# Summing the experts' rows: eight rows on TensorE instead of five on TensorE and three on VectorE

## The chip, the cores and the metric

The kernel runs on one core of one Trainium2 chip. The metric is device microseconds of one execution, median of several. Five engines work side by side and meet at semaphores: TensorE (PE; its weight loads are listed as PEld), VectorE (DVE), ScalarE (ACT), GpSimd (POOL) and SyncE (SP), whose queue issues most of the transfers.

## The reference, cut to what matters

A two-layer network on 512 tokens of width 1024 (256 context, 256 latent); layer 1 finishes only the 256 latent ones. Each layer ends with a mixture of experts in which each token takes 8 of 64 experts and one shared expert, and then a residual and a layer norm:

```
gate = ROUTED_SCALE * gate / jnp.sum(gate, -1, keepdims=True)
...
return acc.at[tok].add((hb @ w2[e]) * g[:, None]), None
...
shared = (jax.nn.silu(tf @ sw1) * (tf @ sw3)) @ sw2
return acc[:n_tok] + shared
...
h_lat = layer_norm(DEEPNORM_ALPHA * h_lat + (mod_lat[5] * f_lat...), ln_w[l, 1], ln_b[l, 1])
```

So per token: the sum over 8 experts of gate times row, plus the shared expert's row; times a conditioning gate (`mod`); plus a multiple of the residual; layer norm.

## The kernel before, in words

The program is a sequence of stages; a stage is a block in which every engine has its own instruction stream, and the next block starts when all engines are through. Everything is fp32. For each layer a routing stage chooses the experts, a blocks stage computes one row per token and expert and scatters the rows to DRAM (`y_rows`, eight rows of a token one behind the other), and `expert_residual_stage` adds them up. The change is in this last stage alone. It runs twice: in layer 0 over four tiles of 128 tokens, in layer 1 over two.

SP loads the shared expert's down weights (`sh_down`, 1 MB), then the rows in pairs: one transfer brings two of the eight rows of 128 tokens (1 MB), so four pairs make a tile. The pairs go through a ring of 13 places; layer 0 has 16 pairs, so its last three wait until a place is free. Behind the first pair SP also loads the norm's weights (`ln`).

ACT builds, for each tile and each row that PE is to add, a 128x128 diagonal matrix with that row's gates (`diag`, identity times gate). A matmul with such a diagonal as weights multiplies each token's row by its gate, and PSUM adds it up. PE goes tile by tile: per tile four matmuls of 512 columns for the shared expert (line 1347: two halves of the hidden width by two halves of the output width), then for rows 0 to 4 two matmuls of 512 columns each (line 1354), all into the same two PSUM banks. Each tile has two banks of its own, so PE never waits for a bank.

DVE goes tile by tile in `gather_up(n)`: row 5 times gate (line 1370), rows 6 and 7 times gate added on (line 1372, twice), the two PSUM halves added (line 1377, twice), times the conditioning gate (line 1378), plus the residual (line 1379), the norm's statistics (lines 1381 to 1383). Then `finish(n - 1)` of the tile before (lines 1397 and 1398), and `scale(n)` (lines 1388 and 1389). ACT takes the root (line 1414) and normalizes (line 1416). The last tile's `finish` ends the stage. DVE's order is fixed by the code: while it waits for PE in `gather_up(n)`, `finish(n - 1)` stands behind that wait.

Of the kernel before, what the change touches and what calls it, by code (L numbers as in the profile page):

```python
# [15 lines left out]
P = 128  # L16
D = 1024
# [11 lines left out]
TOPK = 8  # L29
# [37 lines left out]
ALU = mybir.AluOpType  # L67
ACT = mybir.ActivationFunctionType
# [72 lines left out]
def new_sem(g, name):  # L141
    g.n_sems += 1
    sem = g.nc.alloc_semaphore(f"{name}_{g.n_sems}")
    g.sems.append(sem)
    return sem
# [64 lines left out]
def load_expert(eng, slot, pieces):  # L210

    return eng.dma_start(slot.rearrange("p (c x) -> p c x", x=PIECE), pieces.rearrange("c p x -> p c x"))
# [1085 lines left out]
def expert_residual_stage(g, l, tiles, r, y_dram):  # L1298


    nc = g.nc
    nt = len(tiles)
    (ln_loaded, step, rooted, normed, diag_made, rows_used, rows_added) = (new_sem(g, x) for x in (
        "ln_loaded", "ln_step", "ln_root", "ln_normed", "diag_made", "y_rows_used", "y_rows_added"))
    BY_PE = 5
    BY_DVE = TOPK - BY_PE
    PAIRS = TOPK // 2
    RING = 13
    fetched = [new_sem(g, f"y_fetched{s}") for s in range(RING)]
    rows = y_dram.rearrange("(n p j k) d -> n j p k d", p=P, j=PAIRS, k=2)  # L1310
    room = r["w"][:].rearrange("p s c -> p (s c)")
    ring = room[:, 0:RING * 2 * D].rearrange("p (u k d) -> p u k d", k=2, d=D)
    diag = room[:, RING * 2 * D:RING * 2 * D + nt * BY_PE * P].rearrange("p (u c) -> p u c", c=P)
    rest = room[:, RING * 2 * D + nt * BY_PE * P:]
    sh_down, sh_down_loaded = rest[:, 0:2 * D], new_sem(g, "sh_down_loaded")
    ln, z = (rest[:, (2 + 2 * i) * D:(4 + 2 * i) * D].rearrange("p (a d) -> p a d", a=2) for i in range(2))
    with ExitStack() as ctx:
        sb = lambda n, shape: ctx.enter_context(nc.sbuf_tensor(f"xln_{n}{l}", shape, F32))
        stats, mv = sb("stats", [P, 2, 2, 6]), sb("mv", [P, 4, 4])
        marks = {}  # L1320

        def piece(n, k):
            u = n * PAIRS + k // 2
            return u % RING, 16 * (u // RING + 1)

        with nc.Block() as block:
            @block.sync
            def _(sp):
                load_expert(sp, sh_down, g.dram["experts"][l * (EXPERTS + 1), W13 // PIECE:]).then_inc(sh_down_loaded, 16)
                for u in range(nt * PAIRS):  # L1330
                    if u >= RING:
                        n, j = (u - RING) // PAIRS, (u - RING) % PAIRS
                        by_pe = min(2 * j + 2, BY_PE)
                        sp.wait_ge(rows_used, n * BY_PE + by_pe)
                        if 2 * j + 2 > BY_PE:
                            sp.wait_ge(rows_added, n * BY_DVE + 2 * j + 2 - BY_PE)
                    sp.dma_start(ring[:, u % RING], rows[u // PAIRS, u % PAIRS]).then_inc(fetched[u % RING], 16)
                    if u == 0:
                        sp.dma_start(ln, g.dram["ln_rows"][l, 1]).then_inc(ln_loaded, 16)

            @block.tensor
            def _(pe):
                pe.wait_ge(sh_down_loaded, 16)
                for n in range(nt):
                    for m in range(2):
                        for half in range(2):
                            nc.tensor.matmul(g.bank[2 * n + half][:], r["sh_hidden"][m][:, n * P:(n + 1) * P],  # L1347
                                             sh_down[:, m * D + half * 512:m * D + (half + 1) * 512], start=m == 0, stop=False)
                    for k in range(BY_PE):
                        at, count = piece(n, k)  # L1350
                        pe.wait_ge(fetched[at], count)
                        pe.wait_ge(diag_made, n * BY_PE + k + 1)
                        for half in range(2):
                            last = nc.tensor.matmul(g.bank[2 * n + half][:], diag[:, n * BY_PE + k], ring[:, at, k % 2, half * 512:(half + 1) * 512],  # L1354
                                                    start=False, stop=k == BY_PE - 1)
                        last.then_inc(rows_used, 1)

            @block.vector
            def _(dve):
                link = Chain(dve, step)  # L1360

                def gather_up(n):
                    i, zz = tiles[n], z[:, n % 2]
                    v = 1 if i < 2 else 0
                    for k in range(BY_PE, TOPK):
                        at, count = piece(n, k)
                        dve.wait_ge(fetched[at], count)
                        gate, row = r["gate"][:, n, k:k + 1], ring[:, at, k % 2]
                        if k == BY_PE:
                            nc.vector.tensor_scalar(zz, row, gate, None, ALU.mult).then_inc(rows_added, 1)  # L1370
                        else:
                            nc.vector.scalar_tensor_tensor(zz, row, gate, zz, ALU.mult, ALU.add).then_inc(rows_added, 1)
                        dve.wait_ge(rows_added, n * BY_DVE + k - BY_PE + 1)
                    dve.wait_ge(rows_used, (n + 1) * BY_PE)
                    for half in range(2):
                        cols = slice(half * 512, (half + 1) * 512)
                        link(nc.vector.tensor_tensor(zz[:, cols], zz[:, cols], g.bank[2 * n + half][:], ALU.add))  # L1377
                    link(nc.vector.tensor_tensor(zz, zz, g.mod_row[:, v], ALU.mult))  # L1378
                    link(nc.vector.scalar_tensor_tensor(zz, g.h[:, i], ALPHA, zz, ALU.mult, ALU.add))  # L1379
                    for half in range(2):  # L1380
                        link(nc.vector.bn_stats(stats[:, n % 2, half], zz[:, half * 512:(half + 1) * 512]))  # L1381
                    link(nc.vector.bn_aggr(mv[:, n, 0:2], stats[:, n % 2]))  # L1382
                    link(nc.vector.tensor_scalar(mv[:, n, 2:3], mv[:, n, 1:2], EPS, None, ALU.add))  # L1383
                    marks["var", n] = link.n

                def scale(n):
                    dve.wait_ge(rooted, n + 1)
                    link(nc.vector.reciprocal(mv[:, n, 2:3], mv[:, n, 3:4]))  # L1388
                    link(nc.vector.scalar_tensor_tensor(mv[:, n, 3:4], mv[:, n, 0:1], -1.0, mv[:, n, 2:3], ALU.mult, ALU.mult))  # L1389
                    marks["scale", n] = link.n  # L1390

                def finish(n):
                    zz = z[:, n % 2]
                    dve.wait_ge(normed, n + 1)  # L1394
                    if n == 0:
                        dve.wait_ge(ln_loaded, 16)
                    link(nc.vector.tensor_tensor(zz, zz, ln[:, 0], ALU.mult))  # L1397
                    link(nc.vector.tensor_tensor(g.h[:, tiles[n]], zz, ln[:, 1], ALU.add))  # L1398

                for n in range(nt):  # L1400
                    gather_up(n)
                    if n:
                        finish(n - 1)
                    scale(n)
                finish(nt - 1)

            @block.scalar
            def _(act):
                for n in range(nt):
                    for k in range(BY_PE):  # L1410
                        nc.scalar.activation(diag[:, n * BY_PE + k], g.ident, ACT.Copy, scale=r["gate"][:, n, k:k + 1]).then_inc(diag_made, 1)
                for n in range(nt):
                    act.wait_ge(step, marks["var", n])
                    nc.scalar.activation(mv[:, n, 3:4], mv[:, n, 2:3], ACT.Sqrt).then_inc(rooted, 1)
                    act.wait_ge(step, marks["scale", n])
                    nc.scalar.activation(z[:, n % 2], z[:, n % 2], ACT.Identity, bias=mv[:, n, 3:4], scale=mv[:, n, 2:3]).then_inc(normed, 1)  # L1416
# [1064 lines left out]
```

## Time and profile before

| what | value |
|---|---|
| median of 3 runs | 2253.8 us (2253.52 to 2259.19) |
| the profiled execution: time / span | 2257.79 us / 2256.0 us |
| PE busy | 1924.1 us (85%) |
| DVE busy | 847.4 us (38%) |
| POOL busy | 655.2 us (29%) |
| ACT busy | 287.6 us (13%) |
| mean granted TensorE clock | 0.928 |
| the stage in layer 0 | from 1219.0 us to 1287.6 us of the span |
| the stage in layer 1 | from 2206.9 us to 2251.1 us of the span |

The profiled execution's time is the span from its first to its last instruction and 1.79 us around it. Shares are of the whole span; the two calls of the changed stage are about 5% of it, so the table says little of them. The times inside these two stretches do.

### The profile page before, as it was taken

What the parts mean: (1) busy time and instruction counts of PE and PEld (TensorE: products, weight loads), DVE (VectorE), ACT (ScalarE), POOL (GpSimd) and SP (SyncE); (2) the same over time, 40 slices, a digit from 0 to 9 for tenths busy, and PEclk for the clock granted to TensorE, in tenths of its full rate; (3) what the DMA queues carried; (4) which work ended last, traced back from release to release, by engine and by line L of the source; (5) the groups of instructions that cost most, each with busy time, mean ns of one, the idle gap of its engine ahead of it and who ended that gap; (6) DMA issues with size and microseconds to landing.
All of it is one profiled execution on the core that took longest, in us unless ns stands there. A gap on an engine that the chain in (4) does not pass through costs nothing. (4 is left out here: it accounts for less than half of the span.)

```text
span 2256.0 us, 31768 instructions
## 1 busy us (share of the span) xinstructions
PE 1924.1 (85%) x10720; PEld 984.6 (44%) x10721; DVE 847.4 (38%) x1771; ACT 287.6 (13%) x566; POOL 655.2 (29%) x948
## 2 busy tenths in 40 slices
PE   6999988976799989999996797696689878877894
PEld 2333344734455445555553333244455444443442
DVE  0224458834623223333331737433443222222224
ACT  2123354112000000000001200201100000000001
POOL 1000000000356546666661000000056444434430
PEclk9999999998799999999998899798799999989997
DMA  8655410131489999989993560405369999999935
GB/s 353 259 213 215 170 39 0 68 158 50 194 338 411 412 414 404 388 339 411 388 365 163 231 233 28 186 0 220 130 255 408 413 413 413 413 412 410 408 137 205
DMA packets 99717, 601.65 MB, mean 267 GB/s; under 512 B 23120, under 2 KB 23227, under 8 KB 40188
## 3 DMA queue, kind: packets, MB, share of 16 engines
q1 hardware_dynamic: 64396, 499.67, 54.6%
q0 software_dynamic: 35248, 100.98, 12.1%
q8 instruction: 50, 0.82, 0.1%
q14 instruction: 23, 0.19, 0.0%
HBM read 590.50 MB, written 51.92 MB: 285 GB/s over the span
## 5 line engine op out<-in xcount | busy, mean ns | idle before, releaser
L1737 PE MATMUL bank<-moe_w,blk_xT 128*64 128x256 f32 x5632 | 683.7, 398 | 0.0
L1737 PEld LDWEIGHTS bank<-moe_w,blk_xT 128*64 128x64 f32 x5632 | 406.7, 143 | 219.7 <-issue 33.4
L1748 PE MATMUL bank<-moe_w,xt 128*64 128x512 f32 x1408 | 332.1, 592 | 1.5 <-DVE xt L1825 1.5
L1664 POOL DMA_INDIRECT ada_rows<-v_tokens,blk_gidx x264 | 272.5, 1032 | 140.8 <-issue 135.4
L1813 DVE STREAM_TRANSPOSE blk_xT<-ada_rows 128x512 f32<-128x512 f32 x132 | 94.0, 712 | 454.3 <-PE bank L1737 434.6
L494 PE MATMUL bank<-moe_w,xt 128*128 128x512 f32 x544 | 246.2, 609 | 14.0 <-DMA moe_w<-in_odd_w_in 9.7
L1680 POOL DMA_INDIRECT y_rows<-xt,blk_sidx x176 | 180.0, 1023 | 96.5 <-issue 53.8
L1796 ACT ACTIVATE xt<-bank 128x128 f32<-128x128 f32 x174 | 48.3, 278 | 1057.3 <-PE bank L1737 1057.3
L1832 DVE COPY xt<-bank 128x512 f32<-128x512 f32 x176 | 121.8, 692 | 149.3 <-PE bank L1748 149.3
L494 PEld LDWEIGHTS bank<-moe_w,xt 128*128 128x128 f32 x544 | 104.0, 195 | 150.3 <-issue 138.5
L1748 PEld LDWEIGHTS bank<-moe_w,xt 128*64 128x64 f32 x1408 | 101.1, 137 | 127.4 <-issue 100.5
L1730 PE MATMUL bank<-base,xt 128*128 128x128 f32 x176 | 58.1, 330 | 97.2 <-DMA moe_w<-in_experts 95.1
L1730 PEld LDWEIGHTS bank<-base,xt 128*128 128x128 f32 x176 | 24.5, 139 | 242.3 <-issue 137.0
L490 PE MATMUL bank<-xt,moe_w 128*128 128x512 f32 x256 | 123.6, 633 | 3.2 <-PEq L373 3.2
L1657 POOL COPY blk_gidx<-moe_gather 128x2 uint32 (+1 forms) x176 | 31.7, 182 | 249.2 <-DVE blk_xT L1813 247.4
L1216 PE MATMUL bank<-moe_w 128*128 128x512 f32 x192 | 90.3, 630 | 15.2 <-DMA router_w<-in_router_w 15.2
L1664 POOL DMA_INDIRECT blk_came<-v_tokens,blk_gidx x88 | 90.6, 1030 | 43.6 <-issue 43.6
L1813 DVE STREAM_TRANSPOSE blk_xT<-blk_came 128x512 f32<-128x512 f32 x44 | 31.3, 712 | 138.4 <-PE bank L1737 138.4
L490 PEld LDWEIGHTS bank<-xt,moe_w 128*128 128x128 f32 x256 | 49.5, 201 | 70.1 <-issue 66.7
L1825 DVE COPY xt<-bank 128x128 f32<-128x128 f32 x174 | 49.4, 284 | 76.1 <-PE bank L1730 76.1
L247 POOL DMA_DIRECT2D moe_w<-in_ada_w x20 | 10.6, 531 | 204.4 <-PE bank L260 204.4
L1595 POOL TENSOR_TENSOR moe_w<-moe_w,router_val 128x512 f32<-128x512 f32 x4 | 8.3, 2080 | 198.1 <-DVE moe_w L1522 198.1
(382 smaller groups left out, 1651.6 us busy)
## 6 DMA issues: line engine op xcount, KB each, us to landing
moe_w<-in_experts SPq DMA_DIRECT2D x128, 3072.0 KB, 31.5
moe_w<-in_ada_w POOLq DMA_DIRECT2D x20, 2048.0 KB
moe_w<-y_rows SPq DMA_DIRECT2D x24, 1024.0 KB, 20.2
moe_w<-in_even_w_in SPq DMA_DIRECT2D x8, 2048.0 KB, 8.5
moe_w<-in_odd_w_in SPq DMA_DIRECT2D x7, 2048.0 KB, 12.6
moe_w<-in_ada_w SPq DMA_DIRECT2D x4, 2048.0 KB, 14.5
ada_rows<-v_tokens,blk_gidx POOLq DMA_INDIRECT x264
moe_w<-in_even_w_out SPq DMA_DIRECT2D x1, 4096.0 KB, 13.8
```

What stands on the lines that cost most here:

```text
L490: last = nc.tensor.matmul(g.bank[n % BANKS][:, 0:b - a], w[:, k, j * P:(j + 1) * P], g.xt[:, k, a:b], start=k == 0, stop=k == KT - 1)
L494: last = nc.tensor.matmul(g.bank[n % BANKS][:], g.xt[:, k, i * P:(i + 1) * P], w[:, k, :], start=k == 0, stop=k == KT - 1)
L1216: last = nc.tensor.matmul(g.bank[u % 4][:], g.mix[:, k, i * P:(i + 1) * P], w[:, k, half * 512:(half + 1) * 512], start=k == 0, stop=k == ...
L1664: pool.indirect_dma_start(came[q][:, u], None, v_quarters, bass.IndirectOffsetOnAxis(ap=gidx[q][:, u:u + 1], axis=0), bounds_check=4 * n_t ...
L1680: pool.indirect_dma_start(y_halves, bass.IndirectOffsetOnAxis(ap=sidx[q][:], axis=0), y[:, q], None, bounds_check=2 * TOPK * n_tok - 1, oo ...
L1730: nc.tensor.transpose(g.bank[2][:, 0:P], hidden, g.ident).then_inc(hid_turned, 1)
L1737: last = nc.tensor.matmul(g.bank[1][64 * h:64 * h + 64, 0:HID], xT[:, k], w[:, s, (2 * k + h) * HID:(2 * k + h + 1) * HID], start=k == 0, ...
L1748: last = nc.tensor.matmul(g.bank[3][64 * h:64 * h + 64, :], hT[:, 64 * m:64 * m + 64], w[:, s, at:at + 512], start=m == 0, stop=m == 1)
L1796: nc.scalar.activation(silu, g.bank[1][:, 0:P], ACT.Silu).then_inc(silu_done, 1)
L1813: nc.vector.transpose(xT[:].rearrange("p k (u t) -> p u k t", u=2), came[q].rearrange("p u (k t) -> p u k t", k=KT)).then_inc(xt_ready, 1)
L1825: nc.vector.tensor_copy(hT, g.bank[2][:, 0:P]).then_inc(hid_ready, 1)
L1832: nc.vector.tensor_copy(y[:, q], g.bank[3][:]).then_inc(y_ready, 1)
```

## The change

TensorE adds all eight rows of a token, through eight diagonals per tile in place of five. DVE loses lines 1370 and 1372; the add of the PSUM halves and the multiply by the conditioning gate become one multiply per half that reads PSUM directly. ACT builds 32 diagonals in place of 20 in layer 0 and 16 in place of 10 in layer 1. The diagonals take more room, so the pieces behind them in the same buffer move up. SP's wait for a free ring place now counts PE's rows alone.

```diff
-    BY_PE = 5
-    BY_DVE = TOPK - BY_PE
...
-                        n, j = (u - RING) // PAIRS, (u - RING) % PAIRS
-                        by_pe = min(2 * j + 2, BY_PE)
-                        sp.wait_ge(rows_used, n * BY_PE + by_pe)
-                        if 2 * j + 2 > BY_PE:
-                            sp.wait_ge(rows_added, n * BY_DVE + 2 * j + 2 - BY_PE)
+                        sp.wait_ge(rows_used, 2 * (u - RING + 1))
...
-                    for k in range(BY_PE):
+                    for k in range(TOPK):
                         at, count = piece(n, k)
                         pe.wait_ge(fetched[at], count)
-                        pe.wait_ge(diag_made, n * BY_PE + k + 1)
+                        pe.wait_ge(diag_made, n * TOPK + k + 1)
                         for half in range(2):
-                            last = nc.tensor.matmul(g.bank[2 * n + half][:], diag[:, n * BY_PE + k], ring[:, at, k % 2, half * 512:(half + 1) * 512],
-                                                    start=False, stop=k == BY_PE - 1)
+                            last = nc.tensor.matmul(g.bank[2 * n + half][:], diag[:, n * TOPK + k], ring[:, at, k % 2, half * 512:(half + 1) * 512],
+                                                    start=False, stop=k == TOPK - 1)
                         last.then_inc(rows_used, 1)
...
-                    for k in range(BY_PE, TOPK):
-                        at, count = piece(n, k)
-                        dve.wait_ge(fetched[at], count)
-                        gate, row = r["gate"][:, n, k:k + 1], ring[:, at, k % 2]
-                        if k == BY_PE:
-                            nc.vector.tensor_scalar(zz, row, gate, None, ALU.mult).then_inc(rows_added, 1)
-                        else:
-                            nc.vector.scalar_tensor_tensor(zz, row, gate, zz, ALU.mult, ALU.add).then_inc(rows_added, 1)
-                        dve.wait_ge(rows_added, n * BY_DVE + k - BY_PE + 1)
-                    dve.wait_ge(rows_used, (n + 1) * BY_PE)
+                    dve.wait_ge(rows_used, (n + 1) * TOPK)
                     for half in range(2):
                         cols = slice(half * 512, (half + 1) * 512)
-                        link(nc.vector.tensor_tensor(zz[:, cols], zz[:, cols], g.bank[2 * n + half][:], ALU.add))
-                    link(nc.vector.tensor_tensor(zz, zz, g.mod_row[:, v], ALU.mult))
+                        link(nc.vector.tensor_tensor(zz[:, cols], g.bank[2 * n + half][:], g.mod_row[:, v, cols], ALU.mult))
                     link(nc.vector.scalar_tensor_tensor(zz, g.h[:, i], ALPHA, zz, ALU.mult, ALU.add))
...
-                    for k in range(BY_PE):
-                        nc.scalar.activation(diag[:, n * BY_PE + k], g.ident, ACT.Copy, scale=r["gate"][:, n, k:k + 1]).then_inc(diag_made, 1)
+                    for k in range(TOPK):
+                        nc.scalar.activation(diag[:, n * TOPK + k], g.ident, ACT.Copy, scale=r["gate"][:, n, k:k + 1]).then_inc(diag_made, 1)
```

How the instructions stand on PE at the start of the stage in layer 0, before: the branch into the stage, the first tile's shared-expert matmuls (line 1347) and its ten diagonal matmuls (line 1354), and then the second tile's shared-expert matmuls.

```order
L1341 UNCONDITIONAL_BRANCH
L1347 MATMUL bank<-moe_w,moe_sh_hidden 128x512 x2
L1347 MATMUL bank<-moe_w,xt 128x512 x2
L1354 MATMUL bank<-moe_w 128x512 x10
L1347 MATMUL bank<-moe_w,moe_sh_hidden 128x512 x2
L1347 MATMUL bank<-moe_w,xt 128x512 x2
```

The same place on PE in the changed kernel, where these lines have the numbers 1341 and 1348:

```order
L1335 UNCONDITIONAL_BRANCH
L1341 MATMUL bank<-moe_w,moe_sh_hidden 128x512 x2
L1341 MATMUL bank<-moe_w,xt 128x512 x2
L1348 MATMUL bank<-moe_w 128x512 x16
L1341 MATMUL bank<-moe_w,moe_sh_hidden 128x512 x2
L1341 MATMUL bank<-moe_w,xt 128x512 x2
```

Nothing changes place; each tile has 16 diagonal matmuls in place of 10, 20 matmuls in all in place of 14.

On DVE, the second tile of layer 0 before, from its first row to the end of `scale(1)`; the two rows with lines 1397 and 1398 are `finish(0)`:

```order
L1370 TENSOR_SCALAR moe_w<-moe_w,moe_gate 128x1024
L1372 SCALAR_TENSOR_TENSOR moe_w<-moe_w,moe_gate 128x1024 x2
L1377 TENSOR_TENSOR moe_w<-moe_w,bank 128x512 x2
L1378 TENSOR_TENSOR moe_w<-moe_w,mod_row 128x1024
L1379 SCALAR_TENSOR_TENSOR moe_w<-h,moe_w 128x1024
L1381 BN_STATS xln_stats<-moe_w 128x6 x2
L1382 BN_AGGR xln_mv<-xln_stats 128x2
L1383 TENSOR_SCALAR xln_mv<-xln_mv 128x1
L1397 TENSOR_TENSOR moe_w<-moe_w 128x1024
L1398 TENSOR_TENSOR h<-moe_w 128x1024
L1388 RECIPROCAL xln_mv<-xln_mv 128x1
L1389 SCALAR_TENSOR_TENSOR xln_mv<-xln_mv 128x1
```

The same tile on DVE in the changed kernel:

```order
L1362 TENSOR_TENSOR moe_w<-bank,mod_row 128x512 x2
L1363 SCALAR_TENSOR_TENSOR moe_w<-h,moe_w 128x1024
L1365 BN_STATS xln_stats<-moe_w 128x6 x2
L1366 BN_AGGR xln_mv<-xln_stats 128x2
L1367 TENSOR_SCALAR xln_mv<-xln_mv 128x1
L1381 TENSOR_TENSOR moe_w<-moe_w 128x1024
L1382 TENSOR_TENSOR h<-moe_w 128x1024
L1372 RECIPROCAL xln_mv<-xln_mv 128x1
L1373 SCALAR_TENSOR_TENSOR xln_mv<-xln_mv 128x1
```

Four instructions of 1024 elements are gone, the first instruction of a tile now waits for all eight rows on PE, and the rest keeps its order.

## Rows read from the trace of the kernel before

**Rows 1.** Chain of work that ended last, layer 1: start us, us, what.

```profile
2211.70 6.09 PE bank L1347 x8
2217.79 8.58 PE bank L1354 x20
2226.38 3.43 PE bank L1347 x8
2229.81 8.60 PE bank L1354 x20
...
2238.50 0.70 DVE moe_w L1377
...
2239.94 1.24 DVE moe_w L1378
...
2241.20 1.24 DVE moe_w L1379
...
2249.86 1.22 DVE h L1398
```

**Rows 2.** Timeline of PE, layer 0: start us, us, instruction, count, idle before.

```profile
1228.73 3.60 PE L1354 MATMUL bank<-moe_w 128*128 128x512 f32 x8
1232.71 5.42 PE L1354 MATMUL bank<-moe_w 128*128 128x512 f32 x12 [0.38 <-DMA moe_w<-y_rows]
1237.97 1.88 PE L1347 MATMUL bank<-moe_w,moe_sh_hidden 128*128 128x512 f32 x4
...
1249.98 1.88 PE L1347 MATMUL bank<-moe_w,moe_sh_hidden 128*128 128x512 f32 x4
...
1262.00 1.88 PE L1347 MATMUL bank<-moe_w,moe_sh_hidden 128*128 128x512 f32 x4
...
1265.43 8.75 PE L1354 MATMUL bank<-moe_w 128*128 128x512 f32 x20
1289.26 6.45 PE L384 MATMUL bank<-base,h 128*128 128x128 f32 x32 [15.08 <-PEq L152]
1295.55 3.74 PE L347 MATMUL bank<-base,mods 128*128 128x128 f32 x32
```

**Rows 3.** Timeline of DVE, layer 0, the same columns.

```profile
1235.18 0.75 DVE L1370 TENSOR_SCALAR moe_w<-moe_w,moe_gate 128x1024 f32<-128x1024 f32 x1 [27.19 <-DMA moe_w<-y_rows]
1237.75 2.61 DVE L1372 SCALAR_TENSOR_TENSOR moe_w<-moe_w,moe_gate 128x1024 f32<-128x1024 f32 x2 [1.81 <-DMA moe_w<-y_rows]
...
1262.78 1.41 DVE L1377 TENSOR_TENSOR moe_w<-moe_w,bank 128x512 f32<-128x512 f32 x2
...
1271.54 0.76 DVE L1370 TENSOR_SCALAR moe_w<-moe_w,moe_gate 128x1024 f32<-128x1024 f32 x1
1272.33 2.61 DVE L1372 SCALAR_TENSOR_TENSOR moe_w<-moe_w,moe_gate 128x1024 f32<-128x1024 f32 x2
1274.97 1.41 DVE L1377 TENSOR_TENSOR moe_w<-moe_w,bank 128x512 f32<-128x512 f32 x2
1276.42 1.23 DVE L1378 TENSOR_TENSOR moe_w<-moe_w,mod_row 128x1024 f32<-128x1024 f32 x1
...
1286.34 1.23 DVE L1398 TENSOR_TENSOR h<-moe_w 128x1024 f32<-128x1024 f32 x1
```

**Rows 4.** Windows: stretch, length, busy (count) per engine, PEclk, DMA share, GB/s.

```profile
1266.00:1270.00 4.00, 4.00 (x11) 1.76 (x10) 3.79 (x7) 0.20 (x1) 0.00 (x0) 1.00 0.01 6
...
1278.00:1280.00 2.00, 0.00 (x0) 0.00 (x0) 1.93 (x3) 0.00 (x0) 0.00 (x0) 0.50 0.00 0
```

**Rows 5.** Timeline of SP and ACT in layer 0, of DVE in layer 1.

```profile
1219.04 5.95 ACT L1411 ACTIVATE moe_w<-base,moe_gate 128x128 f32<-128x128 f32 x20 [16.10 <-PEq L1632]
...
1220.34 22.89 SPq L1337 DMA_DIRECT2D moe_w<-y_rows  x15
...
2224.18 2.61 DVE L1372 SCALAR_TENSOR_TENSOR moe_w<-moe_w,moe_gate 128x1024 f32<-128x1024 f32 x2 [1.81 <-DMA moe_w<-y_rows]
```

**Rows 6.** Timeline of PE in the blocks stage of layer 0, the same columns.

```profile
1196.86 1.89 PE L1748 MATMUL bank<-moe_w,xt 128*64 128x512 f32 x8
```

More of the change, by code:

```diff
@@ L1302, in expert_residual_stage @@
     nt = len(tiles)
-    (ln_loaded, step, rooted, normed, diag_made, rows_used, rows_added) = (new_sem(g, x) for x in (
-        "ln_loaded", "ln_step", "ln_root", "ln_normed", "diag_made", "y_rows_used", "y_rows_added"))
-    BY_PE = 5
-    BY_DVE = TOPK - BY_PE
+    (ln_loaded, step, rooted, normed, diag_made, rows_used) = (new_sem(g, x) for x in (
+        "ln_loaded", "ln_step", "ln_root", "ln_normed", "diag_made", "y_rows_used"))
     PAIRS = TOPK // 2
@@ L1312, in expert_residual_stage @@
     ring = room[:, 0:RING * 2 * D].rearrange("p (u k d) -> p u k d", k=2, d=D)
-    diag = room[:, RING * 2 * D:RING * 2 * D + nt * BY_PE * P].rearrange("p (u c) -> p u c", c=P)
-    rest = room[:, RING * 2 * D + nt * BY_PE * P:]
+    diag = room[:, RING * 2 * D:RING * 2 * D + nt * TOPK * P].rearrange("p (u c) -> p u c", c=P)
+    rest = room[:, RING * 2 * D + nt * TOPK * P:]
     sh_down, sh_down_loaded = rest[:, 0:2 * D], new_sem(g, "sh_down_loaded")
```

## The prediction, made before the changed kernel ran

> **What bounds the kernel now.** The whole program's shares say nothing about a stage that takes 5% of the span, so I read the chain of work that ended last, then the timelines of PE and DVE in the two calls of the changed stage, and last the windows, SP and ACT around them.
>
> The chain shows layer 1, since it is the last stage: PE's matmuls follow each other from 2211.70 to 2238.41 without a piece of anything else, and then DVE and ACT have the end alone, to 2251.08 [rows 1]. So layer 1 is PE's time plus a tail of 12.67 us. PE sets the end there, and DVE's gate-and-add instructions are not on the chain at all: they were done while PE still worked on the tile.
>
> In layer 0 two engines run almost level. PE begins its second, third and fourth tile at 1237.97, 1249.98 and 1262.00, 12.02 us apart, with no wait between them [rows 2]. DVE needs 12.19 us for a tile (1262.78 to 1274.97, both the first PSUM add of a tile) [rows 3]. DVE falls behind by a little with each tile and ends at 1287.57, which is 13.39 us after PE's end at 1274.18 [rows 2, 3]. With layer 1's tail of 12.67 it would have ended 0.72 us earlier. That 0.72 us is all that DVE as the slower engine costs now.
>
> **The price of one row on PE.** The code issues 14 matmuls a tile, the trace has 28 records: each fp32 matmul shows as two. From 1237.97 to 1262.00 there are 56 records in 24.03 us, 0.4291 us from start to start [rows 2]. A row is two matmuls, four records, 1.72 us. This was at a granted clock of 1.00, the 2.4 GHz level [rows 4].
>
> One rule would make it cheaper. The Trainium skill (TensorE: Matmul & The Clock Gate, Back-to-back issue gap) gives about 131 ns per matmul of 512 columns in a sustained stream, and N/2.4 plus 2.5 ns for the isolated one, which is 216 ns. The trace's 0.4291 us for a record agrees with neither as it stands; it is about twice the second. By the first, an estimate of the sum below would be 72 x 0.131 - 3.2 = 6 us in place of 27.7. I take the row, since it is this very instruction in this very place.
>
> **The change part by part.**
>
> *Added on PE.* Three rows more per tile, 12 records. Layer 0: 4 tiles, 48 records, 20.60 us. Layer 1: 2 tiles, 24 records, 10.30 us. Nothing hides them. PE's only wait inside the stage after its start is 0.38 us [rows 2], and a tile grows from 28 to 40 records, 17.16 us.
>
> *Removed on DVE.* Per tile 0.79 us for the first product (1271.54 to 1272.33), 2.64 for the other two (1272.33 to 1274.97) and 1.26 for the full-width multiply, the last now folded into the PSUM reads [rows 1, 3]. That is 4.69 us, so DVE needs 7.50 us for a tile. But PE now needs 17.16, so DVE waits nearly 10 us a tile and what it saves is worth only two things: the 0.72 us by which it lagged in layer 0, and what leaves the tail.
>
> *The tail.* After PE's last matmul DVE still has the two PSUM reads, the residual, the statistics, then `finish` of the tile before (it is queued behind the wait for PE, as before), `scale`, and its own `finish` behind ACT's normalization. Only the multiply of line 1378 leaves: 1.26 us (2239.94 to 2241.20) [rows 1]. The tail becomes 11.41 us in both layers.
>
> *The new multiply out of PSUM.* It replaces an add of the same shape, 1.41 us for both halves [rows 3]. Its bounds: as cheap as one full-width multiply, 1.23 us, or twice that, 2.46 [rows 3]. That is -0.2 to +1.05 us a layer. I take 1.41: same engine, shape and PSUM operand.
>
> *ACT's diagonals* cost 5.95 / 20 = 0.30 us each [rows 5]. The 32 end at about 1228.6 in place of 1225; the first tile's eight are ready at 1221.4, while PE needs its first only at 1228.73 [rows 2, 5]. The cover is the load and multiply of the shared expert. Without it ACT would make a row in 0.30 us against PE's 1.72, so it could not hold PE up.
>
> *Arrivals.* PE now needs pair 2 at 1232.71 + 8 x 0.4291 = 1236.14 and pair 3 at 1239.57. Pair 2 landed at 1235.18 and pair 3 at 1237.75, each when DVE's wait for it ended [rows 3]. Pairs come 2.57 us apart, 10.3 a tile, against PE's 17.16, so the margin of 0.96 us only grows. In layer 1 pair 3 landed at 2224.18 [rows 5]; PE needs it at about 2217.8 + 24 x 0.4291 = 2228.1 [rows 1].
>
> *SP's wait.* The last three pairs now wait for two, four and six rows on PE, that is until about 1232.3, 1236.1 and 1239.6. Before, the last of the 15 issues ended at 1243.2 [rows 5]. Nothing but those pairs stands behind the wait. All transfers were through by 1266 [rows 4], and the fourth tile needs its first pair at about 1280.9. It costs nothing; it would only if those transfers slipped by 15 us.
>
> *The next stage* starts on PE 1.69 us after DVE's end (1289.26) [rows 2, 3]. PE idled 15.08 us before it, and will now idle about 13.1. The clock had fallen to 0.50 (1.2 GHz) by the stretch from 1278 to 1280, 4 to 6 us into that idle time [rows 4], so I expect the same slow entry. Its first 32 matmuls of 128 columns took 6.45 us against 3.74 for 32 of the same shape right behind [rows 2]; so the clock can give or take up to 2.7 us there.
>
> **The sum.** Layer 0: PE ends at 1274.18 + 20.60 = 1294.78, DVE at 1306.19, against 1287.57: +18.6 us. Layer 1: +10.30 - 1.26 = +9.0. Together 72 x 0.4291 - 3.24 = **+27.7 us**, 1.2%. The profiled execution would take 2257.79 + 27.7 = 2285.5. It lies 4.0 us above the median of the three runs; on that median the forecast is **2281.5 us**.
>
> **The rivals.**
>
> *Not slower: arrivals bound a tile.* If PE waited for rows anyway, three more rows per tile would fill waits. DVE's savings would then show: 2253.8 - 3.2 = 2250.6 us. The place is line 1354's wait for a pair. For all 72 records to hide, pairs would have to land 17.16 / 4 = 4.29 us apart. To stay within 6.8 us of before (0.3%, about what runs of this kernel can tell from no change), 49 of the 72 would have to hide. For it speaks one wait of 0.38 us in the first tile; against it 2.57 us between pairs and three tiles without any wait [rows 2, 3]. Chance 3%.
>
> *Records overlap, so that added ones are cheap.* Eight records of 512 columns took 1.89 us in the blocks stage, 0.236 each [rows 6]. At that price it is 72 x 0.236 - 3.2 = 13.8, 2267.6 us. But those use 64 weight columns, and the diagonal has 128; 128-column records stand 0.4291 apart in the same accumulation [rows 2]. The Trainium skill's sustained figure above is this rival at its furthest, and the trace gives it no support. The change would come out even only below 3.24 / 72 = 0.045 us a record. Chance 5%.
>
> *Dearer than forecast.* The PSUM multiply at its upper bound in both layers (+2.1), a slower entry of the next stage (+2.7), and runs like the slowest before (+5.4): above 2289 us. Chance 6%.
>
> **How the numbers follow.** The forecast has 86%. Its bounds are 27.7 - 2.7 - 0.4 = 24.6 and 27.7 + 2.7 + 2.1 = 32.5, so 2278.4 to 2286.3 on the median. Up it takes part of the spread of the runs (2253.5 to 2259.2), to 2289. Down I go 3 us towards the overlap rival, to 2275. That leaves under 2 in 10 outside. Slower by over 0.3%: forecast, dearer case and nearly all of the overlap rival, 95%. Within 0.3%: most of the not-slower rival, 3%. Faster: 2%, since even free rows on PE would bring only 3.2 us, 0.14%.
>
> **What would show it.** Right: PE starts its tiles in layer 0 17.2 us apart with records 0.429 apart and no wait on the rows. DVE idles about 10 us before each tile's first PSUM read, released by PE. DVE ends 11.4 us after PE in both layers. The stage in layer 0 is 18.6 us longer, in layer 1 9.0. Wrong: records closer than 0.429, waits of PE for the rows, a tail other than 11.4, or a difference outside the two calls, above all in layer 0's next stage.

## The result, and the profile after

The changed kernel takes 2289.0 us (median of 4 runs, 2283.0 to 2291.8), the kernel before 2256.5 us in the same comparison (4 runs, 2253.5 to 2263.9). The ratio is 1.0126, with a 95% interval of 1.0092 to 1.016: slower by 28.4 us, between 21 and 36. (The two medians themselves lie 32.5 us apart; the ratio is not their quotient.) The forecast was +27.7 us. The profiled execution took 2286.44 us, against 2285.5 forecast for it.

The runs of either kernel spread over 9 to 10 us, so the size is read better from the two stretches that the change touches. I call the length of the stage the time from SP's first transfer in it (the shared expert's down weights) to the end of DVE's last instruction. Before it was 1287.57 - 1219.00 = 68.6 us in layer 0 and 2251.08 - 2206.92 = 44.2 in layer 1.

The chain of work that ended last, in the changed kernel (start us, us, what), answers to [rows 1]:

```profile
2231.69 5.70 PE bank L1341 x8
2237.39 13.73 PE bank L1348 x32
2251.12 3.43 PE bank L1341 x8
2254.55 13.75 PE bank L1348 x32
...
2268.39 0.70 DVE moe_w L1362
...
2269.84 1.23 DVE moe_w L1363
...
2278.50 1.23 DVE h L1382
```

It has the same shape: PE without a break, then the tail alone. A tile's rows are 32 records in place of 20. Line 1378's multiply is gone between the PSUM reads (line 1362) and the residual (line 1363).

The timeline of PE in layer 0 (start us, us, instruction, count, idle before) answers to [rows 2]:

```profile
1225.91 3.41 PE L1341 MATMUL bank<-moe_w,moe_sh_hidden 128*128 128x512 f32 x4 [16.62 <-DMA moe_w<-in_experts]
...
1230.87 3.60 PE L1348 MATMUL bank<-moe_w 128*128 128x512 f32 x8
1234.70 10.57 PE L1348 MATMUL bank<-moe_w 128*128 128x512 f32 x24 [0.23 <-DMA moe_w<-y_rows]
1245.10 1.88 PE L1341 MATMUL bank<-moe_w,moe_sh_hidden 128*128 128x512 f32 x4
...
1262.27 1.88 PE L1341 MATMUL bank<-moe_w,moe_sh_hidden 128*128 128x512 f32 x4
...
1279.44 1.88 PE L1341 MATMUL bank<-moe_w,moe_sh_hidden 128*128 128x512 f32 x4
...
1282.87 13.90 PE L1348 MATMUL bank<-moe_w 128*128 128x512 f32 x32
1309.89 5.75 PE L384 MATMUL bank<-base,h 128*128 128x128 f32 x32 [13.12 <-PEq L152]
```

Tiles begin 17.17 us apart (12.02 before): 34.34 us for 80 records is 0.4293 us each. The only wait for rows is in the first tile, as before. The profile lists 0.23 us of it as idle time; from start to start it is 0.40 us, since the listed end of a matmul lies behind the start of the next (eight records begin within 8 x 0.4291 = 3.43 us and are listed with 3.60).

DVE in layer 0, the start of its second, third and fourth tile and its end, and what ACT did first, answer to [rows 3, 5]; the last fence is the row of the waits that has DVE's sum (us in total, times, longest):

```profile
1262.54 1.42 DVE L1362 TENSOR_TENSOR moe_w<-bank,mod_row 128x512 f32<-128x512 f32 x2 [11.97 <-PE bank L1348]
...
1279.71 1.42 DVE L1362 TENSOR_TENSOR moe_w<-bank,mod_row 128x512 f32<-128x512 f32 x2 [9.69 <-PE bank L1348]
...
1296.87 1.42 DVE L1362 TENSOR_TENSOR moe_w<-bank,mod_row 128x512 f32<-128x512 f32 x2 [9.69 <-PE bank L1348]
...
1306.98 1.23 DVE L1382 TENSOR_TENSOR h<-moe_w 128x1024 f32<-128x1024 f32 x1
```

```profile
1221.08 9.45 ACT L1395 ACTIVATE moe_w<-base,moe_gate 128x128 f32<-128x128 f32 x32 [16.11 <-PEq L1616]
```

```profile
DVE moe_w L1362 <- PE bank L1348: 66.6, 4, 35.3
```

DVE now idles 9.69 us before a tile, released by PE. The multiply out of PSUM takes 1.42 us for both halves, as the add did (1.41). ACT's 32 diagonals take 9.45 us and end at 1230.53, ahead of PE's first row, for which nothing waited.

The stage began at 1221.04 and 2226.86, and ended at 1308.21 and 2279.72: 87.2 us in layer 0, +18.6, and 52.9 in layer 1, +8.7. Together +27.3 us. The rest of the 28.6 us by which the span grew lies where nothing changed: the stage of layer 0 began 2.0 us later, and between the two stages 0.7 us less went by.

### The profile page after: what moved, and what is told of

The parts are those of the page before. It is cut to its first block and busy times, and to the rows that moved or that the text cites. A ratio compares the mean times of both kernels' runs of the same rounds, so it can differ in the third digit from the quotient of the medians.

```text
span 2284.6 us, 31905 instructions
## 1 busy us (share of the span) xinstructions
PE 1956.7 (86%) x10792; PEld 998.5 (44%) x10793; DVE 820.2 (36%) x1747; ACT 292.5 (13%) x584; POOL 653.1 (29%) x948
## 5 line engine op out<-in xcount | busy, mean ns | idle before, releaser
L1216 PE MATMUL bank<-moe_w 128*128 128x512 f32 x192 | 87.9, 616 | 12.9 <-DMA router_w<-in_router_w 12.9
L1348 PE MATMUL bank<-moe_w 128*128 128x512 f32 x192 | 83.6, 593 | 0.2 <-DMA moe_w<-y_rows 0.2
```

What stands on the lines that cost most here:

```text
L1216: last = nc.tensor.matmul(g.bank[u % 4][:], g.mix[:, k, i * P:(i + 1) * P], w[:, k, half * 512:(half + 1) * 512], start=k == 0, stop=k == ...
```

## The experiments

All are read by the length of the stage in one profiled execution each, since single executions spread too much elsewhere. Layer 0 and layer 1, us:

| kernel | measured | my theory | before it ran, the rival |
|---|---|---|---|
| before | 68.6, 44.2 | | |
| changed | 87.2, 52.9 | 87.2, 53.2 | |
| changed, five rows only | 67.6, 42.8 | 66.6, 42.9 | 87 or above 68.6 |
| changed, gate apart | 88.1, 54.2 | 88.4, 54.1 | 92.2 |
| changed, finish first | 85.6, 50.7 | 85.0, 50.7 | 87.2, 52.9 |
| before, four rows on PE | 72.3, 43.8 | 72.5, 43.8 | 61.0, 40.8 |
| before, split by tile | 67.6, 43.0 | 68.6, 42.5 | 71.2, up to 48 |
| the same, norm's weights later | 66.0, 40.5 | 66.0, 40.0 | 67.5, 41.5 |

**Five rows only.** Is the loss the added records and nothing else?

```diff
-                        sp.wait_ge(rows_used, 2 * (u - RING + 1))
+                        sp.wait_ge(rows_used, min(2 * (u - RING + 1), 5))
...
-                    for k in range(TOPK):
+                    for k in range(5):
...
-                                                    start=False, stop=k == TOPK - 1)
+                                                    start=False, stop=k == 4)
...
-                    dve.wait_ge(rows_used, (n + 1) * TOPK)
+                    dve.wait_ge(rows_used, (n + 1) * 5)
+                    at, count = piece(n, TOPK - 1)
+                    dve.wait_ge(fetched[at], count)
```

> The changed kernel, but rows 5 to 7 of each token are left out of the sum: PE adds rows 0 to 4, DVE does only what it does in the changed kernel. Read by the length of the stage, from SP's first transfer of it to DVE's last instruction: before 68.6 us in layer 0 and 44.2 in layer 1, changed kernel 87.2 and 52.9. If the loss is the 72 added records on PE alone (my theory), PE ends as early after the stage's start as before, the tail is 1.26 us shorter, and the 0.72 us of DVE's lag is gone: 66.6 us in layer 0, 42.9 in layer 1, and (87.2 - 66.6) / 48 = 0.429 us a record. If the wait for the arrivals of the rows set a tile, all rows still arrive and the stage stays near 87. If the new multiply out of PSUM or DVE's later start cost something of their own, it stays above 68.6 and 44.2.

Measured: 67.6 and 42.8 us. So arrivals don't set a tile, and the new DVE code costs nothing of its own: without the added records the stage is shorter than before in both layers. Layer 0 is 1.0 us longer than forecast. PE's timeline in layer 0 shows where:

```profile
1224.37 3.78 PE L1341 MATMUL bank<-moe_w,moe_sh_hidden 128*128 128x512 f32 x4 [16.63 <-DMA moe_w<-in_experts]
1227.94 3.06 PE L1341 MATMUL bank<-moe_w,xt 128*128 128x512 f32 x4
1230.84 8.75 PE L1348 MATMUL bank<-moe_w 128*128 128x512 f32 x20
...
1266.89 8.75 PE L1348 MATMUL bank<-moe_w 128*128 128x512 f32 x20
```

The first eight records took 6.47 us (1224.37 to 1230.84) where they took 4.96 in the changed kernel (1225.91 to 1230.87). They begin at a granted clock of 0.50, the 1.2 GHz level, and it rose later here. The windows (stretch, length, busy (count) of PE, PEld, DVE, ACT and POOL, PEclk, DMA share, GB/s), first this kernel, then the changed one:

```profile
1224.00:1228.00 4.00, 3.63 (x5) 1.57 (x6) 0.00 (x0) 4.00 (x15) 0.00 (x0) 0.50 1.01 426
1228.00:1232.00 4.00, 4.00 (x8) 1.72 (x7) 0.00 (x0) 2.25 (x5) 0.00 (x0) 0.71 1.01 420
```

```profile
1225.74:1229.04 3.30, 3.13 (x4) 1.45 (x5) 0.00 (x0) 3.30 (x13) 0.00 (x0) 0.53 1.00 422
1229.04:1233.04 4.00, 4.00 (x11) 1.74 (x10) 0.00 (x0) 2.77 (x7) 0.00 (x0) 1.00 1.01 422
```

From the first row on the comparison is clean: PE ends 44.80 us later here (at 1275.64) and 65.90 later there (at 1296.77). Less the 0.40 us that the changed kernel's first tile stood still for pair 1 (pairs count from 0; 1234.70, not 1234.30), the 48 records cost 20.7 us, 0.431 each.

**Gate apart.** Does DVE's saving count only in the tail?

```diff
-                        link(nc.vector.tensor_tensor(zz[:, cols], g.bank[2 * n + half][:], g.mod_row[:, v, cols], ALU.mult))
+                        link(nc.vector.tensor_copy(zz[:, cols], g.bank[2 * n + half][:]))
+                    link(nc.vector.tensor_tensor(zz, zz, g.mod_row[:, v], ALU.mult))
```

> The changed kernel with one part of the change undone: DVE copies the two PSUM halves and multiplies by the conditioning gate in an instruction of its own, as wide as before. If DVE's work counts only in the tail after PE's last matmul (my theory), each layer's stage is longer by one 1024-wide multiply, 1.26 us, though six such multiplies are added: 88.4 us in layer 0, 54.1 in layer 1 (up to 0.4 us either way in layer 1 for the time at the lower clock at its start). If DVE still paced the tiles, layer 0 would grow by 4 x 1.26 = 5.0 us, to 92.2.

Measured: 88.1 and 54.2, that is +0.9 and +1.4 us. DVE in layer 0's last tile:

```profile
1301.34 1.42 DVE L1362 COPY moe_w<-bank 128x512 f32<-128x512 f32 x2 [8.43 <-PE bank L1348]
1302.79 1.22 DVE L1363 TENSOR_TENSOR moe_w<-moe_w,mod_row 128x1024 f32<-128x1024 f32 x1
```

Its idle time before the tile is 8.43 us, 1.26 less than in the changed kernel: three of the four multiplies vanished in it, the fourth is in the tail. (In layer 0 PE's end came 0.35 us sooner after the stage's start: this run did not have the wait for pair 1 in its first tile.) The rival, DVE still pacing the tiles, is out.

**Finish first.** What was queued behind DVE's wait for PE?

```diff
-                    gather_up(n)
                     if n:
                         finish(n - 1)
+                    gather_up(n)
```

> The changed kernel with finish(n - 1) issued ahead of gather_up(n), so that it is no longer queued behind the wait for PE. If DVE is idle for about 9.7 us a tile there (my theory), it fits in whole, and the last tile's tail loses 2.52 us less the 0.3 us of ACT's root that it covered: about 2.2 us shorter in each layer, 85.0 us and 50.7 us. If DVE had no free time ahead of that wait, nothing changes: 87.2 and 52.9.

Measured: 85.6 and 50.7, -1.6 and -2.2 us. DVE in layer 0:

```profile
1290.15 1.23 DVE L1381 TENSOR_TENSOR moe_w<-moe_w 128x1024 f32<-128x1024 f32 x1 [1.38 <-ACT moe_w L1400]
1291.41 1.23 DVE L1382 TENSOR_TENSOR h<-moe_w 128x1024 f32<-128x1024 f32 x1
1300.67 1.42 DVE L1362 TENSOR_TENSOR moe_w<-bank,mod_row 128x512 f32<-128x512 f32 x2 [8.04 <-PE bank L1348]
...
1305.57 0.16 DVE L1372 RECIPROCAL xln_mv<-xln_mv 128x1 f32<-128x1 f32 x1 [0.34 <-ACT xln_mv L1398]
```

The third tile's `finish` now lies ahead of the wait, which is still 8.04 us long, and what it covered of ACT's root, 0.34 us, shows. Layer 0 gained 0.6 us less than forecast for the reason in the first experiment: its first eight records took 5.96 us in place of 4.96, less the 0.40 us wait for pair 1 that it then did not have. Read from PE's end to DVE's, which leaves that out, the tail is 9.23 us in both layers, 2.2 us less than the changed kernel's 11.44 and 11.42.

**Four rows on PE.** Does the price per row hold in the other direction?

```diff
-    BY_PE = 5
+    BY_PE = 4
```

> The kernel before with the split moved one row the other way: four rows on PE, four on DVE. If PE and DVE run side by side and the longer one sets a tile (my theory), DVE sets layer 0: its first tile still ends with the arrival of pair 3, the next three are 1.31 us longer each, so 68.6 + 3.9 = 72.5 us. In layer 1 PE ends 3.4 us earlier, but DVE's rows of the second tile then end last, at about 0.4 us ahead of before: 43.8 us. The rival, PE alone sets both layers (its price per row would then hold in this direction too): 68.6 - 0.7 - 6.9 = 61.0 and 44.2 - 3.4 = 40.8 us.

Measured: 72.3 and 43.8. DVE's second and third tile in layer 0:

```profile
1252.67 0.75 DVE L1370 TENSOR_SCALAR moe_w<-moe_w,moe_gate 128x1024 f32<-128x1024 f32 x1
1253.46 3.93 DVE L1372 SCALAR_TENSOR_TENSOR moe_w<-moe_w,moe_gate 128x1024 f32<-128x1024 f32 x3
1257.42 1.41 DVE L1377 TENSOR_TENSOR moe_w<-moe_w,bank 128x512 f32<-128x512 f32 x2
...
1270.93 1.41 DVE L1377 TENSOR_TENSOR moe_w<-moe_w,bank 128x512 f32<-128x512 f32 x2
```

DVE waits for nobody and takes 13.51 us a tile, one row of 1.31 more than before's 12.19. PE finished long before (its third tile at 1263.35, 7.6 us ahead of that PSUM add). So in layer 0 five rows is the best of the three splits that ran (four, five, eight): below it the stage grows by DVE's price per row, above it by PE's. Six and seven did not run. In layer 1 four rows came out 0.4 us shorter than five, as forecast: with five PE sets the end there, with four DVE does.

**A split for each tile.** In the first tile DVE waits for arrivals anyway.

```diff
-    BY_PE = 5
-    BY_DVE = TOPK - BY_PE
+    BY_PE = [3, 5, 5, 5] if nt == 4 else [2, 5]
+    PE0, DVE0 = ([sum(x[:n]) for n in range(nt + 1)] for x in (BY_PE, [TOPK - c for c in BY_PE]))
```

with `PE0[n]` and `DVE0[n]` in the place of `n * BY_PE` and `n * BY_DVE` throughout.

> The kernel before with a split for each tile: PE adds 3, 5, 5 and 5 rows in layer 0 (before: 5 each) and 2 and 5 in layer 1; DVE adds the others. In each layer's first tile DVE waits for the arrival of pairs 2 and 3 anyway, so more rows of that tile should cost it nothing, while PE gets to the second tile sooner. My theory (the longer engine sets the end): in layer 0 DVE is the longer one already, so the stage stays at 68.6 us; in layer 1 PE ends 5.1 us earlier, DVE's rows of the second tile then end last, 1.65 us ahead of before: 42.5 us against 44.2. If rows moved to DVE cost the stage 1.3 us each wherever they are, layer 0 grows by 2.6 us to 71.2, and layer 1 by up to 3.9.

Measured: 67.6 and 43.0. The two and three rows more on DVE cost next to nothing in the first tile, as forecast. Layer 0 came out 1.0 us shorter than forecast, since pair 2 landed 15.0 us after the stage's start in this run and 16.2 in the kernel before; why it came earlier stays open. Layer 1 gained 1.2 us, not 1.7. PE's second tile, the PSUM add behind it, and the windows from PE's wait on:

```profile
2237.52 10.53 PE L1353 MATMUL bank<-moe_w 128*128 128x512 f32 x20 [2.05 <-DMA moe_w<-y_rows]
```

```profile
2248.16 1.41 DVE L1376 TENSOR_TENSOR moe_w<-moe_w,bank 128x512 f32<-128x512 f32 x2 [0.34 <-PE bank L1353]
```

```profile
2235.50:2237.50 2.00, 0.00 (x0) 0.00 (x0) 1.97 (x2) 0.00 (x0) 0.00 (x0) 1.00 1.01 422
2237.50:2240.80 3.30, 3.28 (x4) 1.51 (x5) 3.16 (x5) 0.00 (x0) 0.00 (x0) 0.50 1.02 425
2240.80:2246.00 5.20, 5.20 (x13) 2.28 (x12) 4.62 (x9) 1.45 (x2) 0.00 (x0) 0.99 0.65 268
```

PE came to the second tile so early that it waited 2.05 us for the rows. Right behind that wait the granted clock stood at 0.50 for 3.3 us, and the 20 records took 10.53 us, not 8.75; DVE then waited 0.34 us for PE. The arrivals alone do not set the end: with records at the price of the higher clock PE would have been through at 2246.27, ahead of DVE, which was ready at 2247.82. The wait and the lower clock behind it together do, and the forecast for this run had neither. The other 0.2 us is in the first tile: its PSUM add began 20.1 us after the stage's start, 19.9 before, with pair 2 landing 0.15 us later.

**The same, with the norm's weights fetched behind the eighth pair.**

```diff
-                    if u == 0:
+                    if u == 7:
                         sp.dma_start(ln, g.dram["ln_rows"][l, 1]).then_inc(ln_loaded, 16)
```

> The same split, and the norm's weights (1 MB, needed only by the first finish) are fetched behind the eighth pair in place of the first, so that pairs 1 to 7 land about 2.5 us earlier. My theory: DVE's first tile ends with the arrival of pair 3, so the whole of DVE's chain moves up by 2.5 us in both layers: 66.0 us in layer 0 (68.6 before), 40.0 in layer 1 (44.2 before), together 6.7 us less than before, 0.3%, which is at the edge of what the runs can tell. If PE's chain or the arrival of later pairs is the longer one by then, less of it comes through: not under 67.5 and 41.5.

Measured: 66.0 and 40.5 us. Over the program 2253.6 us (11 runs) against 2258.6 (15 runs of the kernel before), ratio 0.9982 with an interval of 0.9973 to 0.9991: 4.1 us faster, between 2.0 and 6.1. The two stages of the profiled execution give 6.3, just beyond that; where the other 2 us went is open. The later fetch without the split did not run, so how the gain divides between the two is not shown. DVE in layer 0 (the wait for pair 1, the wait for pair 2, the first and the last tile's PSUM add):

```profile
1229.96 0.75 DVE L1369 TENSOR_SCALAR moe_w<-moe_w,moe_gate 128x1024 f32<-128x1024 f32 x1 [22.18 <-DMA moe_w<-y_rows]
1232.53 5.25 DVE L1371 SCALAR_TENSOR_TENSOR moe_w<-moe_w,moe_gate 128x1024 f32<-128x1024 f32 x4 [1.81 <-DMA moe_w<-y_rows]
1237.81 1.41 DVE L1376 TENSOR_TENSOR moe_w<-moe_w,bank 128x512 f32<-128x512 f32 x2
...
1272.21 1.41 DVE L1376 TENSOR_TENSOR moe_w<-moe_w,bank 128x512 f32<-128x512 f32 x2
```

Pair 2 landed 13.7 us after the stage's start (1218.80) in place of 16.2, and DVE's whole chain moved up with it. In layer 1 it moved 0.5 us less than forecast: pair 2 landed 12.6 us after the stage's start and 14.7 before, 2.1 us sooner and not 2.5, and DVE's four rows behind pair 2, 5.25 us, ended about 0.1 us after the two behind pair 3 would have (an estimate, with pair 3 2.57 us behind pair 2 as in the kernel before). This version beats both kernels, by little.

## Why the prediction was right

*The bound.* Right. PE sets both layers after the change, with no wait but the one in the first tile; DVE is not on the chain before PE's end.

*The price of a row.* Right: 0.4291 us a record forecast, 0.4293 measured in place, 0.431 by taking the three rows out. The Trainium skill's sustained figure (TensorE: Matmul & The Clock Gate, Back-to-back issue gap) of 131 ns for 512 columns finds no support for these fp32 records in any run here. The prediction's estimate of 6 us by that figure took a record for a matmul; by the 36 matmuls that the code adds it would be an estimate of 36 x 0.131 - 3.2 = 1.5 us, still further from what was measured.

*DVE's savings.* Right in place and size. 4.7 us a tile became idle time, as taking one multiply's saving back showed; what counted was 1.26 us a tail and DVE's lag in layer 0.

*The tail.* 11.41 us forecast. From PE's end to DVE's it is 11.44 in layer 0 (1296.77 to 1308.21) and 11.42 in layer 1 (2268.30 to 2279.72, from the chain).

*Arrivals, diagonals, SP's wait.* Costed at nothing, and nothing was seen: the first tile's rows came as reckoned, DVE's idle time had PE as its end each time.

*The sum.* Layer 0 +18.6 forecast and measured. Layer 1 +9.0 forecast, +8.7 measured: its first eight records took 5.53 us (2231.69 to 2237.22), 0.4 less than before, as the clock rose earlier. The entry of the next stage gave 0.7 us (32 matmuls in 5.75 us, 6.45 before), within the 2.7 allowed for it.

*The rivals.* Arrivals don't bound a tile at an even split or with more rows on PE; they held PE up for 2.05 us only where the split by tile sent it to layer 1's second tile 5 us early. Overlapping records would have left the changed kernel's layer 0 at about 78 us (66.6 + 48 x 0.236); it is 87.2. The multiply out of PSUM costs what the add did, so the dearer case had nothing to feed it there.

*The total.* The median, 2289.0 us, lies on the upper edge of the range of 2275 to 2289, 7.5 us above the forecast near its middle. The sum is not the reason: by the ratio it is 28.4 us and by the two stages 27.3, against 27.7. The base is part of it: the kernel before itself came out 2.7 us higher, at 2256.5, in the comparison. The rest is spread, with the changed kernel's four runs 8.8 us apart. The forecast had both only as spread, and neither of the dearer case's mechanisms appeared: the multiply out of PSUM cost no more, and the next stage's entry was shorter. So the mechanism and the difference were right by reckoning; that the median stopped at the edge of the range and not a few us beyond it is luck.

## What to carry to other kernels

When two engines share a sum, price a unit of it on each (here 1.72 us a row on TensorE, 1.31 on VectorE) and compare their time per tile before moving any: at an even split, as in layer 0, every unit moved costs its full price on the receiving engine in each tile that does not wait for its data, and frees idle time on the other. The savings of the engine that waits count only behind the last wait, so look there first: what stands behind it in program order and could go ahead of it was worth 2.2 us a layer, read from PE's end. Where the first tile waits for its data, give the work to the engine that waits, and let nothing that is needed later be fetched ahead of it.

## What the runs showed that I had not expected

The first eight fp32 records of the stage, after some 16.6 us without a matmul in layer 0, took from 4.96 to 6.53 us in these eight profiled kernels, though the code ahead of them is the same. The granted clock stands at 0.50 when they begin and reaches 1.00 some 3 to 6 us later, at another moment in each execution. So stage lengths in which TensorE sets the end repeat to about 1.5 us, while from the first row on PE to its end the three kernels with eight rows agree to 0.1: 65.90 - 0.40 in the changed one, 65.40 in the two made from it.

Most of the spread between executions arose early, in code that is the same in all these kernels: the first of 160 matmuls of a stage of layer 0 began at 163.7 us in one execution and at 168.3 in another. The rows are of line 701, in the kernel with the gate apart and in the last experiment (durations in ns, then first and last start):

```profile
L701 PE MATMUL bank<-moe_w x160: 273/275/378, 168.3 to 336.5; 128*128 128x129 f32 x160
```

```profile
L701 PE MATMUL bank<-moe_w x160: 273/275/378, 163.7 to 331.8; 128*128 128x129 f32 x160
```

That is 4.6 us, more than most of the effects told of here. It is not in what the kernels do but again in TensorE's granted clock. The first 16 records of line 490, and the clock in a stretch of 3 us within them, in the same two executions:

```profile
40.38 9.97 PE L490 MATMUL bank<-xt,moe_w 128*128 128x512 f32 x16 [3.09 <-DMA moe_w<-in_even_w_in]
```

```profile
40.80:43.80 3.00, 3.00 (x4) 1.09 (x4) 0.00 (x0) 0.00 (x0) 3.00 (x6) 0.50 0.77 309
```

```profile
40.26 7.11 PE L490 MATMUL bank<-xt,moe_w 128*128 128x512 f32 x16 [3.22 <-PEq L373]
```

```profile
40.80:43.80 3.00, 3.00 (x9) 1.32 (x8) 0.00 (x0) 0.00 (x0) 3.00 (x6) 1.00 0.81 331
```

These 16 records account for 2.9 of the 4.6 us, and eight records of line 494, which began at 124.38 in the one and 121.39 in the other and took 5.40 and 3.70 us, for 1.7. In the eight profiled executions the 16 records took 7.11, 7.11 and 7.13 us in three (the kernel before among them), 8.83 in the changed kernel and 9.96 to 10.11 in the other four, and line 701 began at 163.7 to 163.8, at 166.1 and at 168.3 to 168.8. So the 2.0 us by which the changed kernel's layer 0 stage began later also arose there. Why the clock stood lower in some executions than in others stays open.
